# State-space operands in two PSUM banks, and recurrent constants behind the first feed-forward block's work

**Profiler page.** How to read it: one execution, slowest core, us unless ns; L and a number is a source line. 1 busy time by engine, 2 the same in 40 slices (tenths; PEclk the granted TensorE clock), 3 DMA queues, 4 the chain that set the end, 5 groups by cost and what they waited for, 6 DMA issues and landing times.

```text
span 3495.0 us, 39308 instructions
## 1 busy us (share of the span) xinstructions
PE 3372.0 (96%) x15603; PEld 2748.3 (79%) x15603; DVE 1715.5 (49%) x1828; ACT 761.7 (22%) x1110; POOL 1473.9 (42%) x723
## 2 busy tenths in 40 slices
PE   7999899999999999998999999999899999999998
PEld 5777677888888888887888888887787777877787
DVE  5444415333233357776423323347767566664641
ACT  4333323000000033334100000023112223232211
POOL 4111765333333355455333333356563322313165
PEclk9999999999999999999999999999999999999999
DMA  5110042111111141123111111133223210211133
GB/s 171 31 31 28 19 139 79 43 48 48 48 48 48 48 144 43 42 67 127 49 48 48 48 48 48 48 108 106 64 78 116 70 39 30 57 30 51 36 120 115
DMA packets 242206, 227.92 MB, mean 65 GB/s; under 512 B 8829, under 2 KB 204069, under 8 KB 242105
## 3 DMA queue, kind: packets, MB, share of 16 engines
q1 hardware_dynamic: 221504, 183.46, 17.3%
q10 hardware_dynamic: 20600, 43.07, 3.6%
HBM read 188.65 MB, written 33.64 MB: 64 GB/s over the span
## 4 chain that ended last, share of the span: by engine, by line
PE 78%; DVE 10%; POOL 4%; issue 3%; ACT 3%; ACTq 1%; DMA 0%; DVEq 0%; SPq 0%; POOLq 0%
PE ps L357 25%; PE ps L359 24%; PE ps L358 24%; PE ps L642 1%; POOL Y L760 1%; PE ps L2566 1%; POOL w_lo L347 1%; POOL w_hi L345 1%; PE ps L1153 1%; ACTq L2170 1%; DVE Y L806 1%; DVE ml_st_lo L2807 1%; ACT b_junk L507 0%; DVE ml_st L2803 0%; PE ps L2033 0%
## 5 line engine op out<-in xcount | busy, mean ns | idle before, releaser
L345 POOL TENSOR_TENSOR w_hi<-raw,one_col 128x1024 fp32r<-128x1024 f32 x275 | 543.0, 1975 | 1780.1 <-PE ps L359 1763.9
L357 PE MATMUL ps<-H_hi,w_hi 128*128 128x512 f32 x2720 | 1084.4, 399 | 40.9 <-POOL w_lo L347 9.6
L359 PE MATMUL ps<-H_hi,w_lo 128*128 128x512 f32 x2720 | 1064.4, 391 | 0.0
L358 PE MATMUL ps<-H_lo,w_hi 128*128 128x512 f32 x2720 | 1063.0, 391 | 0.0
L347 POOL TENSOR_TENSOR w_lo<-raw,w_hi 128x1024 fp32r<-128x1024 f32 x275 | 690.7, 2511 | 21.5
L357 PEld LDWEIGHTS ps<-H_hi,w_hi 128*128 128x128 f32 x2720 | 514.2, 189 | 154.5 <-issue 22.3
L359 PEld LDWEIGHTS ps<-H_hi,w_lo 128*128 128x128 f32 x2720 | 513.0, 189 | 108.9
L358 PEld LDWEIGHTS ps<-H_lo,w_hi 128*128 128x128 f32 x2720 | 514.0, 189 | 102.3 <-issue 1.9
L359 PE MATMUL ps<-w_hi,ffn_f_lo 128*128 128x512 f32 x704 | 273.9, 389 | 0.0
L357 PE MATMUL ps<-w_hi,ffn_f_hi 128*128 128x512 f32 x704 | 273.9, 389 | 0.0
L358 PE MATMUL ps<-w_lo,ffn_f_hi 128*128 128x512 f32 x704 | 273.9, 389 | 0.0
(11 more groups left out here) (479 smaller groups left out, 4678.0 us busy)
## 6 DMA issues: line engine op xcount, KB each, us to landing
raw<-in_w_in SPq DMA_DIRECT2D x49, 512.0 KB
raw<-in_ffn_w_gate SPq DMA_DIRECT2D x44, 512.0 KB
raw<-in_ffn_w_up SPq DMA_DIRECT2D x44, 512.0 KB
raw<-in_ffn_w_down SPq DMA_DIRECT2D x44, 512.0 KB
x_dram<-Y SPq DMA_DIRECT2D x32, 512.0 KB, 5.3
b_X<-x_dram SPq DMA_DIRECT2D x24, 512.0 KB, 5.5
raw<-in_ev_w_in SPq DMA_DIRECT2D x17, 512.0 KB
raw<-in_od_w_in SPq DMA_DIRECT2D x16, 512.0 KB
```

The lines of the kernel that those rows point to most:

```text
L345: pool.tensor_tensor(w_hi[s][:, :n], raw[s][:, :n], one_col[:, :].broadcast_to([P, n]), ALU.mult).then_inc(split_hi, 1)
L357: pe.matmul(o, l_hi, r_hi, start=first, stop=False)
L358: pe.matmul(o, l_hi, r_lo, start=False, stop=False)
L359: return pe.matmul(o, l_lo, r_hi, start=False, stop=last)
```

**Timings so far.**

| what | value |
| --- | --- |
| median of three runs | 3493.07 us (3491.62 to 3495.12) |
| profiled execution | 3496.76 us, span 3495.0 us |
| TensorE matmuls (PE) | busy 3372.0 us, 96% of the span |
| VectorE (DVE) | 1715.5 us, 49% |
| GpSimd (POOL) | 1473.9 us, 42% |
| ScalarE (ACT) | 761.7 us, 22% |
| mean granted TensorE clock | 0.988 |
| `angles` on VectorE | 573.81 to 598.44 us |
| memset of `Y` on VectorE | 617.19 us, 6.88 us long |
| building of `E` on VectorE | 2423.26 to 2464.90 us |
| first `rotate` and `scan` on VectorE | 2464.93 to 2487.82 us; their last pass (L2394) 2.82 us |
| second `rotate` and `scan` on VectorE | 2514.67 to 2524.80 us; their last pass (L2394) 0.69 us |

**Reference program.**

```python
def swiglu(h, w_gate, w_up, w_down):
    return (jax.nn.silu(h @ w_gate) * (h @ w_up)) @ w_down

def s5_branch(u_b, z_b, lam_re, lam_im, log_dt, B_re, B_im, C_re, C_im, D_skip, w_glu, b_glu):
    ...
    mag = jnp.exp(lr * dt)
    a_re = mag * jnp.cos(li * dt)
    a_im = mag * jnp.sin(li * dt)
    ...
    bu_re = jnp.einsum('blgn,gpn->blgp', u, bb_re)
    bu_im = jnp.einsum('blgn,gpn->blgp', u, bb_im)
    ...
    _, _, s_re, s_im = lax.associative_scan(combine, (a_re_b, a_im_b, bu_re, bu_im), axis=1)
    y = (jnp.einsum('blgp,gnp->blgn', s_re, C_re.astype(jnp.float32))
         - jnp.einsum('blgp,gnp->blgn', s_im, C_im.astype(jnp.float32))
         + D_skip.astype(jnp.float32) * u)
    ...
```

**Change tried.** In the first feed-forward block, the block's own passes on ScalarE and VectorE now come before the prelude's constants; on VectorE the order is block, `angles`, memset of `Y`, `rotated`. In the S5 branch, banks 6 and 7 hold what half of `w` held: in `rotate` and `scan` nearly every pass reads or writes one operand there. While `E` is built, the two rotation tables are copied to bank 6, and the temporaries lie in bank 7 (up to n = 16 both, at n = 32 one).

```diff
--- before.py
+++ after.py
@@ -1485,9 +1485,9 @@
         def act(e):
             for s, v in tmp_free:
                 e.wait_ge(s, v)
+            act_block(e, B, 0, first, 0, 0)
             if l == 0:
                 pl["act"](e)
-            act_block(e, B, 0, first, 0, 0)
             with e.Fori(0, LOOPS) as i:
                 for u in range(2):
                     e.wait_ge(y_added, 8 * (B - l + 2 * i + u) + 8)
@@ -1496,12 +1496,12 @@
         def dve(e):
             for s, v in tmp_free:
                 e.wait_ge(s, v)
+            dve_block(e, B, 0, first, 0, 0)
             if l == 0:
                 pl["angles"](e)
-            dve_block(e, B, 0, first, 0, 0)
+            dve_steps(e)(e.memset(Y[:, :, :], 0.0))
             if l == 0:
                 pl["rotated"](e)
-            dve_steps(e)(e.memset(Y[:, :, :], 0.0))
             with e.Fori(0, LOOPS) as i:
                 for u in range(2):
                     dve_block(e, B + 2 * i + 1 + u, 1 - u, loop, 6 * u, i)
@@ -2358,22 +2358,27 @@
             def wide(z):
                 return w[:, z, :].rearrange("p (s k) -> p s k", s=4)
 
+            def bank_wide(b):
+                return ps[:, b, :].rearrange("p (s k) -> p s k", s=4)
+
             def rotate(c):
                 n = 4 * c
+                if c:
+                    e.wait_ge(*y_full(c - 1))
                 o.step(e.tensor_copy(dec[:, :, :], mag8[:, n:n + 4].rearrange("p (s o) -> p s o", o=1).broadcast_to([P, 4, NC])))
                 e.wait_ge(v_done, c + 1)
                 v = pair(2).rearrange("p (s z k) -> p s z k", s=4, z=2)
                 vr, vi = v[:, :, 0, :], v[:, :, 1, :]
                 Er, Ei = E[:, n:n + 4, 0, :], E[:, n:n + 4, 1, :]
                 o.step(e.tensor_tensor(wide(0), Er, vr, ALU.mult))
-                a = o.step(e.tensor_tensor(wide(1), Ei, vi, ALU.mult))
+                a = o.step(e.tensor_tensor(bank_wide(6), Ei, vi, ALU.mult))
                 o.step(e.tensor_tensor(wide(2), Er, vi, ALU.mult))
-                e.tensor_tensor(wide(3), Ei, vr, ALU.mult).then_inc(s_ready, 1)
+                e.tensor_tensor(bank_wide(7), Ei, vr, ALU.mult).then_inc(s_ready, 1)
                 o.after(a)
                 o.step(e.memset(dec[:, :, 0:1], 0.0))
-                o.step(e.tensor_tensor(w[:, 0, :], w[:, 0, :], w[:, 1, :], ALU.add))
+                o.step(e.tensor_tensor(ps[:, 6, :], w[:, 0, :], ps[:, 6, :], ALU.add))
                 e.wait_ge(s_ready, 2 * c + 1)
-                o(e.tensor_tensor(w[:, 2, :], w[:, 2, :], w[:, 3, :], ALU.subtract))
+                o(e.tensor_tensor(ps[:, 7, :], w[:, 2, :], ps[:, 7, :], ALU.subtract))
 
             def scan(c):
                 n = 4 * c
@@ -2381,17 +2386,18 @@
                 decay = dec[:, :, :].rearrange("p s k -> p (s k)")
                 if c:
                     e.wait_ge(out_done, c)
-                o.step(e.tensor_tensor_scan(w[:, 1, :], decay, w[:, 0, :], 0.0, ALU.mult, ALU.add))
-                d = o.step(e.tensor_tensor_scan(w[:, 3, :], decay, w[:, 2, :], 0.0, ALU.mult, ALU.add))
+                o.step(e.tensor_tensor_scan(ps[:, 6, :], decay, ps[:, 6, :], 0.0, ALU.mult, ALU.add))
+                d = o.step(e.tensor_tensor_scan(ps[:, 7, :], decay, ps[:, 7, :], 0.0, ALU.mult, ALU.add))
                 o.after(d)
-                o.step(e.tensor_tensor(wide(2), Ei, wide(3), ALU.mult))
-                a = o.step(e.tensor_tensor(wide(0), Er, wide(1), ALU.mult))
-                d = o.step(e.tensor_tensor(wide(3), Er, wide(3), ALU.mult))
-                o.step(e.tensor_tensor(wide(1), Ei, wide(1), ALU.mult))
+                o.step(e.tensor_tensor(wide(0), Er, bank_wide(6), ALU.mult))
+                a = o.step(e.tensor_tensor(wide(3), Er, bank_wide(7), ALU.mult))
+                o.after(a)
+                d = o.step(e.tensor_tensor(bank_wide(7), Ei, bank_wide(7), ALU.mult))
+                o.step(e.tensor_tensor(bank_wide(6), Ei, bank_wide(6), ALU.mult))
                 o.after(d)
-                o.step(e.tensor_tensor(s[:, 0, :, 1:NC + 1], wide(0), wide(2), ALU.subtract))
+                o.step(e.tensor_tensor(s[:, 0, :, 1:NC + 1], wide(0), bank_wide(7), ALU.subtract))
                 o.after(o.n - 1)
-                e.tensor_tensor(s[:, 1, :, 1:NC + 1], wide(3), wide(1), ALU.add).then_inc(s_ready, 1)
+                e.tensor_tensor(s[:, 1, :, 1:NC + 1], wide(3), bank_wide(6), ALU.add).then_inc(s_ready, 1)
                 o.after(o.n)
                 e.wait_ge(s_ready, 2 * c + 2)
 
@@ -2421,12 +2427,16 @@
 
             powers_of_c(0)
             o.step(e.memset(E[:, :, 0, 0:1], 1.0))
-            o(e.memset(E[:, :, 1, 0:1], 0.0))
+            o.step(e.memset(E[:, :, 1, 0:1], 0.0))
+            turns_ps = [ps[:, 6, z * 256:z * 256 + 16 * (POWERS - 3)].rearrange("p (k n) -> p k n", n=16) for z in range(2)]
+            o.step(e.tensor_copy(turns_ps[0], rot_re[:, 3:POWERS, :]))
+            o(e.tensor_copy(turns_ps[1], rot_im[:, 3:POWERS, :]))
             for k in range(POWERS - 3):
                 n = 1 << k
                 re, im, re_up, im_up = (E[:, :, z, at:at + n] for at in (0, n) for z in range(2))
-                a, b = (t[:, z, 0:STATE_TILES * n].rearrange("p (s n) -> p s n", n=n) for z in range(2))
-                cr, ci = over(rot_re[:, 3 + k, :], n), over(rot_im[:, 3 + k, :], n)
+                a, b = ((ps[:, 7, z * 256:z * 256 + STATE_TILES * n] if n <= 16 else ps[:, 7, :] if n == 32 and z == 0 else t[:, z, 0:STATE_TILES * n])
+                        .rearrange("p (s n) -> p s n", n=n) for z in range(2))
+                cr, ci = over(turns_ps[0][:, k, :], n), over(turns_ps[1][:, k, :], n)
                 o.step(e.tensor_tensor(a, im, ci, ALU.mult))
                 o.step(e.tensor_tensor(b, re, ci, ALU.mult))
                 o.step(e.tensor_tensor(re_up, re, cr, ALU.mult))
```

**Estimate beforehand.** TensorE is busy for 96% of the span, so its waits were taken to count. The terms 4.6 + 2.6 - 2 + 9.1 + 1.5 were summed as 16 us, giving 3477.5 us, range 3470 to 3487.

**Outcome.** About level: a run takes 0.38% less time than it did.

| | before | after |
| --- | --- | --- |
| median | 3493.06 us (3491.35 to 3495.12, six runs) | 3478.06 us (3475.62 to 3483.95, six runs) |
| ratio | | 0.9962, 95% interval 0.9949 to 0.9974 |
| profiled execution | 3496.76 us, span 3495.0 us | 3478.39 us, span 3476.6 us |
| VectorE busy | 1715.5 us | 1685.6 us |
| GpSimd busy | 1473.9 us | 1472.2 us |

The kernel is faster by 15.0 us in the medians. The interval of the ratio is 9 to 18 us.

What follows compares the result with a forecast made beforehand.

Steps and rivals of the forecast that it cites:

- a PSUM operand keeps a pass unstretched: S5 branch: VectorE passes average 3.10 us with both operands in SBUF, 1.22 with one in PSUM; stretching occurs while GpSimd is busy.
- the faster table and the faster scan: S5 branch in PSUM form: table near 25 us instead of 41, first rotation and scan near 12 instead of 22.
- The S5 sum: State-space scan: TensorE's whole 9.1 us wait for the last result goes, and some 1.5 us of slow restart.
- slow restart: First four output products after the scan wait: 2.07 us instead of 0.87 at half pace; some 1.5 us goes.
- The feed-forward sum: First feed-forward block: the 4.6 us wait and 2.6 us of slow matmuls go, 2 us is given back.
- the slow stretch behind it: TensorE after the feed-forward wait: about 13 matmuls at 0.20 us too much, 2.6 us, go.
- the give-back: Second feed-forward block: angles and 6.9 us memset now precede it; VectorE comes near 642 us, TensorE wants its result near 644; 2 us lost.
- little would be lost behind: Behind both places TensorE paces its own weights, so little of the gain should be lost again.

**Why the prediction was right, and which terms it mis-sized.**

The main cause: in the kernel before, TensorE stood 9.1 us for the first scan of the S5 branch, because VectorE's passes with both operands in SBUF were held up by GpSimd's work running beside them; with one operand in PSUM they keep their pace, the scan is done before TensorE wants it, and the S5 stage is 13.2 us shorter (102.70 to 89.52 us). The rest comes from the first feed-forward block, 4.3 us: its passes on VectorE no longer stand behind 24.6 us of constants, and TensorE's wait of 4.6 us for them is gone. The kernel went from 3493.06 to 3478.06 us, with 3477.5 us predicted (the terms as written add up to 15.8 us, which gives 3477.3 us).

- **That a PSUM operand keeps a pass unstretched** was read from two feed-forward passes of one size, 1.22 and 3.10 us. It holds. The two passes differ in their operation too, but the longer one took 1.22 us as well in the first block of the kernel before, where GpSimd was idle. With only the scan's operands in PSUM, its passes took 0.68 us while GpSimd was busy for 9.2 of 10.3 us; before, they took up to 2.82 us, with GpSimd busy for 19.5 of 23.0 us. In the kernel after, beside a busy GpSimd, neighbouring table passes of one size took 1.21 us with an operand in PSUM and 2.99 us with both in SBUF. With only the table in PSUM, the scan's SBUF passes took 0.69 us too, since GpSimd was then nearly idle. With nothing in PSUM and GpSimd's work cut, the table took 19.8 us instead of 41.6 us, and the kernel took 3481.37 us against 3492.62 us. The Trainium skill, page "SBUF — State Buffer", section "Who interferes with whom", states the rule: a VectorE instruction with two SBUF inputs contends with a GpSimd instruction that reads SBUF, and one with at most one SBUF input, outside the 2-port modes, does not. By that rule the three runs come out as they did; the traces agree.
- **Whether both halves of the S5 part are needed** the prediction did not ask: it put the faster table and the faster scan into one early end. By its own figures, 16 us off the table and 10 us off the scan, either one covered the 9.1 us. So it came out: either half alone removes the wait, 3482.29 us with only the scan in PSUM, 3482.62 us with only the table, 3483.40 us with both (the feed-forward as before in all three). With only the scan in PSUM it ends 1.7 us before TensorE comes; with only the table in PSUM the scan moves into a stretch where GpSimd is nearly idle and ends 13 us before. The second half buys reserve, not time. The sizes were near: 21 us measured against 25 us expected for the table, and 10 us, without its wait for inputs, against 12 us for rotation and scan. (Before, the trace has 41.6 and 22.9 us for the two, where the prediction wrote 41 and 22.)
- **The S5 sum, 10.6 us expected (9.1 of wait, 1.5 of slow restart), was too small by 2.6 us.** The wait of before began only when TensorE arrived, and TensorE itself was late there: the second gate group had waited 2.14 us for its weights and ran its first 6.5 us at a mean granted clock of 0.74, where the kernel after waited 1.74 us and ran at 1.00. TensorE so came to the outputs 85.7 us into the stage, in the kernel after 83.5 us: 2.2 us that the wait hid. The restart was 1.9 us (outputs 7.95 against 6.07 us), against 1.5 us expected. With only the feed-forward part, where the weights' wait was 1.91 us and the clock stayed at 1.00, TensorE came 0.4 us later than after, waited 9.2 us, and the restart cost 3.0 us, 12.65 us together. Why the slow restart lasted longer there stays open.
- **The feed-forward sum, 5.2 us expected, came out at 4.3 us**, and with this part alone at 4.4 us. The wait of 4.6 us went and the slow stretch behind it too (18 matmuls in 6 us became 28), 7.2 us together by the starts of the same matmuls in both traces, as expected. The mis-sized term is the give-back, expected at 2 us: VectorE came to the second block at 642.1 us, as counted, but TensorE waited 1.08 and 1.28 us for two of its passes, and behind the second wait it was 4.5 us ahead of before, at the end of the stage 4.3 us. The give-back was thus 2.9 us.
- **That little would be lost behind** is right: from the S5 outputs to the end the shift stays, -18.1 and -18.4 us. The two sums missed in opposite directions, 2.6 us too little and 0.9 us too much, so part of the total's nearness is luck: by the stage lengths the change is worth 17.5 us, by the timed medians 15.0 us with an interval of 9 to 18 us, against 15.8 us summed.

**What to carry to other kernels.**

Where a VectorE chain sets the pace beside GpSimd work, look for passes of one shape with two durations in the trace; the longer one, with GpSimd busy and both inputs in SBUF, can be brought back by putting one input into a free PSUM bank, or by moving the pass to where GpSimd is idle. Before converting more of a chain, compare its end with the consumer's arrival: once it is early, further speed is reserve only. A wait of TensorE is worth its length plus the slow matmuls behind it, where the clock fell (2.5 us behind the wait of 4.6 us, 1.9 to 3.0 us behind those of 9.1 and 9.2 us), and work pushed behind a block must still end before the next block asks.

**What was not expected of the hardware.**

The hold-up runs both ways. In the kernel with GpSimd's work cut, GpSimd's small passes took 0.24 to 0.33 us while VectorE ran small passes, but up to 1.27 us while VectorE ran passes of over 1.2 us from SBUF beside them:

```profile
2421.23 0.24 POOL L1945 TENSOR_TENSOR s_aB<-s_pw,s_bn 128x32 f32<-128x32 f32 x1
...
2433.39 1.22 POOL L1945 TENSOR_TENSOR s_tmp_b<-s_pw,s_bn 128x32 f32<-128x32 f32 x1
```

Even a copy from SBUF to SBUF (of the decay, ahead of the scan) was stretched: 1.16 us with GpSimd busy in the kernel after, 0.43 us with GpSimd idle in the kernel before and in that with only the scan in PSUM. The Trainium skill, page "SBUF — State Buffer", section "Who interferes with whom", counts copies in a 2-port mode among the passes that contend; the traces agree that this copy was held up, but do not show its mode.

A wait of TensorE near 2 us is not always followed by the lower clock. Behind the 2.14 us wait of before the granted clock was 0.74 over 6.5 us; behind waits of 1.73 to 1.91 us in the same place of five other kernels it stayed at 1.00. Behind a wait of 2.01 us, until ScalarE had moved out the second input group, it was 0.74 over 6.5 us in the kernel with GpSimd's work cut, ahead of everything that its edit touches, and stayed at 1.00 behind 2.00 to 2.02 us in the other six. Such a dip can differ between two profiled executions with no part of the change in it.
